# Moving all gathered u rows of the sparse tokens behind the expert search of the dense tokens

**Profiler page.** The page is one execution under the profiler, slowest core; times in us unless marked ns, Lnnn a source line. Parts: engine busy times, 40 slices in busy tenths (PEclk is TensorE's granted clock), DMA queues, the critical chain, the costliest instruction groups (busy, mean ns, idle before and its releaser), DMA issues.

```text
span 1759.0 us, 22141 instructions
## 1 busy us (share of the span) xinstructions
PE 1616.7 (92%) x8149; PEld 1331.2 (76%) x8149; DVE 1335.9 (76%) x2045; ACT 721.0 (41%) x1249; POOL 1028.7 (58%) x622
## 2 busy tenths in 40 slices
PE   3899999997899999997699999997989999999994
PEld 1345576733789999996699999995878888888883
DVE  2494477227424999999988888827889989998997
ACT  2002122420424424332499999933333333333431
POOL 1500164002003578784577778876879988999863
PEclk9898969998999999998899999998999999999997
DMA  7766200361501477784589999998999999999971
GB/s 252 265 229 109 25 3 1 97 215 48 171 21 58 167 258 253 257 280 152 204 333 356 366 353 334 362 388 316 369 354 370 388 375 369 375 385 375 374 273 48
DMA packets 221974, 436.55 MB, mean 248 GB/s; under 512 B 40893, under 2 KB 135722, under 8 KB 220330
## 3 DMA queue, kind: packets, MB, share of 16 engines
q1 hardware_dynamic: 178410, 299.85, 48.8%
q0 software_dynamic: 36864, 134.23, 21.0%
q10 hardware_dynamic: 6592, 1.05, 0.4%
HBM read 377.28 MB, written 56.62 MB: 247 GB/s over the span
## 4 chain that ended last, share of the span: by engine, by line
PE 28%; DVE 20%; DMA 8%; ACT 7%; issue 4%; SPq 1%; POOL 0%; POOLq 0%; DVEq 0%; ACTq 0%
PE ps L1568 8%; PE ps L1569 8%; PE ps L1570 8%; DMA u_raw<-in_peer_uT 5%; ACT hot1h L1477 3%; ACT stage L1485 2%; DVE junk L1629 2%; DMA a_in<-act_scr 2%; DVE eq L1704 2%; ACT uth L1449 1%; DVE eq L1702 1%; DVE wl L1753 1%; DVE cand L1666 1%; DVE route L1705 1%; DVE idx L1664 1%
## 5 line engine op out<-in xcount | busy, mean ns | idle before, releaser
L1428 POOL TENSOR_TENSOR utl<-u_raw,uth 128x1024 fp32r<-128x1024 f32 x128 | 319.6, 2499 | 225.9 <-ACT uth L1449 224.9
L1544 PE MATMUL ps<-h2h,uth 128*128 128x384 f32 x1024 | 352.3, 344 | 16.2 <-POOL utl L1428 12.2
L1545 PE MATMUL ps<-h2l,uth 128*128 128x384 f32 x1024 | 346.5, 338 | 0.0
L1546 PE MATMUL ps<-h2h,utl 128*128 128x384 f32 x1024 | 346.4, 338 | 0.0
L1438 POOL TENSOR_TENSOR vl<-v_raw,vh 128x1024 fp32r<-128x1024 f32 x128 | 311.2, 2432 | 59.6 <-ACT vh L1449 57.8
L1568 PE MATMUL ps<-vh,wh 128*128 128x512 f32 x768 | 302.1, 393 | 16.2 <-DVE wl L1753 13.5
L1569 PE MATMUL ps<-vl,wh 128*128 128x512 f32 x768 | 301.1, 392 | 0.0
L1570 PE MATMUL ps<-vh,wl 128*128 128x512 f32 x768 | 300.8, 392 | 0.0
L1748 DVE TENSOR_TENSOR w_f<-a_in,g_in 128x384 f32<-128x384 f32 x128 | 208.0, 1626 | 58.6 <-DMA a_in<-act_scr 58.0
L1449 ACT ACTIVATE vh<-v_raw 128x1024 fp32r<-128x1024 f32 x128 | 135.4, 1058 | 217.5 <-DMA v_raw<-in_peer_v 175.4
L1544 PEld LDWEIGHTS ps<-h2h,uth 128*128 128x128 f32 x1024 | 195.6, 191 | 18.1 <-POOL utl L1428 13.8
(11 more groups left out here) (345 smaller groups left out, 2480.2 us busy)
## 6 DMA issues: line engine op xcount, KB each, us to landing
u_raw<-in_peer_uT SPq DMA_DIRECT2D x128, 512.0 KB
v_raw<-in_peer_v SPq DMA_DIRECT2D x128, 512.0 KB
w_ada<-in_w_ada SPq DMA_DIRECT2D x12, 2048.0 KB, 9.8
act_scr<-acts SPq DMA_DIRECT2D x64, 384.0 KB
g_scr<-stage SPq DMA_DIRECT2D x12, 2048.0 KB
g_in<-g_scr SPq DMA_DIRECT2D x32, 768.0 KB
a_in<-act_scr SPq DMA_DIRECT2D x64, 384.0 KB
w_q<-in_peer_w_query SPq DMA_DIRECT2D x8, 1024.0 KB, 6.9
```

The costliest lines, as they stand in the source:

```text
L1428: tt(k.utl[b % 3][:, :, :].rearrange(f3), k.u_raw[:, b % 4].rearrange(f3), k.uth[b % 3][:, :, :].bitcast(F32).rearrange(f3), ALU.subtract) ...
L1544: mm(o, hi, k.h2h[:, kt, SP:T], start=(kt == 0), stop=False)
L1545: mm(o, hi, k.h2l[:, kt, SP:T], start=False, stop=False)
L1546: ins = mm(o, lo, k.h2h[:, kt, SP:T], start=False, stop=(kt == DK - 1))
```

**Starting point.**

| what | value |
|---|---|
| median of 3 runs | 1764.61 us (1758.7 to 1765.5) |
| profiled execution, span | 1759.0 us |
| TensorE busy | 1616.7 us (92%) |
| VectorE busy | 1335.9 us (76%) |
| GpSimd busy | 1028.7 us (58%) |
| ScalarE busy | 721.0 us (41%) |
| DMA moved | 436.55 MB, mean 248 GB/s |

**Task.**

```
s1 = einsum('thd,hkd->thk', q[..., :128], keys1)   # 8 heads, 128 keys a side
s2 = einsum('thd,hkd->thk', q[..., 128:], keys2)
v1, i1 = top_k(s1, 16); v2, i2 = top_k(s2, 16)
cand = v1[..., :, None] + v2[..., None, :]         # 256 candidates a head
top_s, top_c = top_k(cand, 16)
expert = e1 * 128 + e2                             # of 16384 experts
g = softmax(top_s)
act = gelu(einsum('thkd,td->thk', u_tab[expert], ht))   # 128 rows of 1024 a token
y = einsum('thk,thkd->td', g * act, v_tab[expert])
```

**Change tried.** No dot products are taken in the search. Four instead of three follow each batch of one-hots, 18 instead of 12 follow the last batch, and the remaining 14 (before: 11) stand between the first weights of the value stage as before. The gathers are issued to match: the first eight, which fill the ring, at block 56, rows 8 to 95 from block 62.5 at 0.6 blocks a row, rows 96 to 127 from block 116 at half a block a row.

```diff
     steps = [[] for _ in range(2 * NBLK)]
     for j in range(2 * SLOTS):
-        if j < 33:
-            at = 14 + 1.4 * j
-        elif j < 105:
-            at = 59 + (j - 33) * 0.777
+        if j < RING:
+            at = 56
+        elif j < 96:
+            at = 62.5 + (j - RING) * 0.6
         elif j < SLOTS:
-            at = 115 + (j - 105) * 0.72
+            at = 116 + (j - 96) * 0.5
         else:
             at = NBLK + 5 + (j - SLOTS) * 0.875
         steps[int(at)].append(j)
...
         for it in range(1, TT):
-            rows = (2, 2, 2, 3, 2)
+            rows = (0, 0, 0, 0, 0)
             topk(it, rows)
             routing(it, rows)
...
         for m in range(NBATCH):
             hots(m)
-            use_rows(3)
-        use_rows(12)
+            use_rows(4)
+        use_rows(18)
```

**Forecast.** VectorE was taken to pace the search, starving TensorE. Minus 28 us for that stall, plus 8 for transfers, plus 8 for GpSimd's ring wait gave about 12 us below the profiled 1759; forecast 1750 us, 1735 to 1767 for 8 in 10.

**Effect.** The edit cost 1.6% of the run time.

The changed kernel takes 1791.43 us against 1762.39 us, medians of four runs each; the ratio is 1.0158, with a 95% interval of 1.0129 to 1.0187. It is 29 us slower.

The account below looks back on a forecast made before the run.

Parts of the forecast that it names:

- The stall at the end of the search goes: End of search, 815.6 to 860 us: TensorE's loss to idling and clock, about 28 us together, was counted as gone.
- the 40 that were worked out: Search: taking out 33 gathered rows was to let VectorE end it about 40 us earlier.
- VectorE has room for a fourth dot product a batch: One-hot stretch, 860 to 1148 us: 24 more rows take VectorE from 247.80 to about 277 of 288 us, which fits.
- GpSimd's wait for the ring stalls TensorE some 8 us at the start: Start of one-hot stretch: row 8's gather waits for row 0, delaying the next low split; some 8 us, less later.
- The transfers cost 8 us: One-hot stretch: 25 rows not fetched ahead add some 36 us to about 27 us of slack; 8 us lost.
- A slack of 27 us: One-hot stretch: DMA room taken as about 27 us, with the share at 0.92 there and 0.94 after.
- The price of 1.4 us a row: One-hot stretch: DMA cost of each gathered row, from 74 rows being 36.7% of the stretch.
- The strongest way to slower: One-hot batches: ring waits in GpSimd's queue recur, 1.5 us each, 36 us over 24, plus lost transfers; near 1776 us.
- any slower time: Whole kernel: slower was given 0.16, within 0.5% 0.24, faster by over 0.5% 0.60.
- The predicted sum: Whole kernel: minus 28 for the search stall, plus 8 transfers, plus 8 ring wait; about 12 us below the profiled 1759.

**Why the prediction was wrong.**

The main cause of the slower time is the place of the gathers in GpSimd's queue. Each gather must wait until its ring buffer has been read, and the changed plan puts it so early that GpSimd waits 94.2 us, with the low splits that TensorE needs held up behind it. Moving these gathers later, by 2.5 blocks at the first and 0.8 at the last, and nothing else, brought 1791.4 us down to 1766.3. The second cause is the load on the DMA engines: leaving out 30 of the gathers, with all dot products kept, brought 1766.3 down to 1743.0. Together these take back more than the 33 us that the freed search is worth, as measured by leaving its 33 rows out altogether (1728.9 us).

- *The stall at the end of the search goes, minus 28 us.* Right, and a little low: the routing weights came 34.5 us earlier, and with the rows left out altogether 33 us reached the end. VectorE was done with the search 35.6 us earlier (817.4 instead of 853.1 us), not the 40 that were worked out, but early enough: TensorE is busy in all of the 14 us before 819 us.
- *VectorE has room for a fourth dot product a batch.* Right as far as it was tried: with the gathers moved later, 30 dot products replaced by a copy of one column moved the time by only 4 us.
- *GpSimd's wait for the ring stalls TensorE some 8 us at the start, less in later batches as the plan's 0.6 blocks a row gives way.* This is the step that failed, in its second half. The start was as said: at block 61 the changed kernel was 34.4 us ahead of the kernel before, and 7.9 us of this lead were lost by block 64. But the lead then went on falling, by another 39.5 us from block 64 to 97. The plan moves on by 0.6 blocks a row where the one-hots use up 56 blocks for 96 rows, or 0.58: four rows a batch gain only 0.07 blocks a batch, so it takes 14 batches to gain one block, and those end near block 97. Until then the wait recurs and shrinks only slowly, from 12.7 us in the first batch to at most 6.4 around the fourteenth, and it feeds itself: a held-up low split holds up TensorE, TensorE's groups hold up the next one-hots, and these the next dot product. The prediction priced it as one delay at the start instead of a cost of every lap (14.1 us a batch instead of 11.9). In the kernel before, with its gathers three blocks earlier and a plan that gains nothing, the wait stayed at 10 to 14 us a batch almost to the end, and the kernel took 180 us longer.
- *The transfers cost 8 us.* Mis-sized: 23 us, as measured by leaving out 30 gathers, about 0.8 us of the kernel's time for each. A slack of 27 us was taken as usable because the DMA share was 0.92 and 0.94; but at these shares ScalarE already waited 21.4 us for u blocks between 860 and 1220 us, and with the gathers moved later the wait is 43.6 us in the same stretch. What is missing to a share of 1 was no slack here: blocks landed late though the DMA engines were not always busy. (The price of 1.4 us a row was a little low too: 36.7% of the 300 us that were looked at is 1.5 us for each of 74 rows.)
- *The strongest way to slower: the ring waits recur in every batch, 1776 us.* The mechanism is the one that came, at 1791 us, though any slower time had been given a chance of only 0.16. Its size of 1.5 us a batch was near: a batch took 14.1 us, and 12.7 with the gathers moved later, so 1.3 to 1.4 us of it are the ring. The other 0.9 us above the 11.9 of before came with the added rows, which the prediction had priced at 8 us in all.

The predicted sum, minus 28 plus 8 plus 8, would with the measured sizes read minus 33 for the search, plus 23 for the transfers, plus 4 for the dot products, plus 25 for the ring: plus 19, against 29 measured. The 10 us between are left open; some of them may be that 30 rows were left out in these runs and not 33.

**What to carry to other kernels.**

When a queue that feeds the bottleneck also issues transfers with a wait of their own, place each of these a good margin after the event that it waits for: here the same gathers cost 25 us less up to 2.5 blocks later, and gathers moved three blocks earlier cost 180 us. If the awaited event itself hangs on the bottleneck, price the wait per lap, not once. And when work is moved to free one stretch, ask what the other stretch has left of the transfer engines: here 30 gathers cost 23 us, 30 dot products 4.

**What the runs showed of the hardware.**

After one of these stalls TensorE came back at half its clock. Windows of the kernel after, first the stall while GpSimd stood in front of a gather (it was issued at 925.98 us), then the matmuls behind it:

```profile
919.00:928.00 9.00, 4.43 (x37) 4.10 (x35) 9.00 (x10) 7.83 (x17) 2.01 (x2) 0.94 0.88 344
930.00:933.00 3.00, 3.00 (x11) 3.00 (x10) 0.00 (x0) 0.00 (x0) 2.82 (x3) 0.50 0.84 276
```

TensorE was busy for 4.43 of the 9 us, and from 930 us its matmuls of 384 columns follow each other every 0.32 us at a granted clock of 0.50 (1.2 of 2.4 GHz); from about 933.9 us they are back at 0.17 to 0.18. Not every wait had this price: after the next one, from 946 to 949 us with TensorE busy for 0.50 us, the granted clock was 1.00. Where the clock falls, the wait costs more than its length, so part of the 25 us of the ring is likely clock: from 826 to 1140 us 0.93 was granted in the changed kernel, and 0.98 with the gathers moved later. How much of the 25 us this makes is not shown.
